# A two-block network on one core: the three layer norms of block two taken token tile by token tile, constants and context loaded beside the second perceptron

**Profiler page.** One profiled execution on the slowest core, in us unless ns is written; L12 is line 12 of the kernel. 1 busy time (PEld: TensorE's weight loads), 2 busy tenths in 40 slices (PEclk: granted clock), 3 DMA queues, 4 the chain that ended last, 5 costly groups with the idle time before them and its releaser, 6 DMA issues.

```text
span 2078.7 us, 25902 instructions
## 1 busy us (share of the span) xinstructions
PE 1841.4 (89%) x9550; PEld 1495.5 (72%) x9550; DVE 1316.8 (63%) x2467; ACT 756.7 (36%) x1173; POOL 38.4 (2%) x35
## 2 busy tenths in 40 slices
PE   4998979999999954999999997787899789998985
PEld 3885558888888824878887885676687568887874
DVE  3775875866876687246555655575785866766334
ACT  4335644432342443334313421325465243333110
POOL 0000000000000000000000000000131000000000
PEclk9999989999999976999999999799999989999997
DMA  4221002345554595234444555122001212223321
GB/s 120 101 93 40 1 18 82 122 151 164 159 166 146 181 188 156 85 118 142 147 145 160 196 192 157 32 81 92 21 1 52 81 51 101 91 92 119 113 91 41
DMA packets 96056, 222.89 MB, mean 107 GB/s; under 512 B 16960, under 2 KB 46272, under 8 KB 95952
## 3 DMA queue, kind: packets, MB, share of 16 engines
q1 hardware_dynamic: 52096, 163.60, 24.6%
q10 hardware_dynamic: 43856, 57.88, 9.0%
HBM read 200.57 MB, written 20.87 MB: 107 GB/s over the span
## 4 chain that ended last, share of the span: by engine, by line
PE 80%; DVE 11%; ACT 4%; issue 2%; DMA 1%; ACTq 1%; DVEq 0%; SPq 0%
PE PS L408 24%; PE PS L409 23%; PE PS L410 23%; PE PS L874 2%; PE PS L858 1%; DVE ST L1807 1%; PE PS L574 1%; DVE mx L1637 1%; PE PS L866 1%; PE PS L558 1%; DVE Sst L1811 1%; DVE Sst L1814 1%; ACTq L927 1%; ACT E L1078 1%; PE PS L504 1%
## 5 line engine op out<-in xcount | busy, mean ns | idle before, releaser
L1413 DVE TENSOR_TENSOR WL<-raw,WH 128x1024 fp32r<-128x1024 f32 x228 | 277.9, 1222 | 368.3 <-ACT WH L971 367.8
L971 ACT CAST WH<-raw 128x1024 fp32r<-128x1024 f32 x228 | 237.9, 1046 | 641.1 <-PE PS L410 585.0
L408 PE MATMUL PS<-XH,WH 128*128 128x512 f32 x928 | 365.3, 394 | 3.8 <-ACT tmp L998 3.1
L410 PE MATMUL PS<-XH,WL 128*128 128x512 f32 x928 | 362.3, 390 | 0.0
L409 PE MATMUL PS<-XL,WH 128*128 128x512 f32 x928 | 362.3, 390 | 0.0
L408 PE MATMUL PS<-WH,AH 128*128 128x512 f32 x688 | 271.2, 394 | 12.2 <-DVE WL L1413 6.8
L410 PE MATMUL PS<-WH,AL 128*128 128x512 f32 x688 | 268.8, 391 | 0.0
L409 PE MATMUL PS<-WL,AH 128*128 128x512 f32 x688 | 268.8, 391 | 0.0
L408 PE MATMUL PS<-WH,XH 128*128 128x512 f32 (+2 forms) x512 | 198.1, 387 | 12.4 <-issue 10.0
L408 PEld LDWEIGHTS PS<-XH,WH 128*128 128x128 f32 x928 | 174.9, 188 | 43.2 <-ACT tmp L998 3.7
L410 PEld LDWEIGHTS PS<-XH,WL 128*128 128x128 f32 x928 | 174.9, 188 | 36.9
(11 more groups left out here) (334 smaller groups left out, 2560.0 us busy)
## 6 DMA issues: line engine op xcount, KB each, us to landing
raw<-units_dram SPq DMA_DIRECT2D x272, 512.0 KB, 3.2
ada_late<-ada_units_dram ACTq DMA_DIRECT2D x48, 512.0 KB, 3.3
wi_scratch<-WIe ACTq DMA_DIRECT2D x16, 512.0 KB, 2.9
ca_scratch<-CAr ACTq DMA_DIRECT2D x32, 256.0 KB, 3.5
WI<-wi_scratch SPq DMA_DIRECT2D x16, 512.0 KB, 7.9
CA<-ca_scratch SPq DMA_DIRECT2D x16, 512.0 KB, 5.1
Tm<-k_scratch SPq DMA_DIRECT2D x8, 512.0 KB, 19.5
bc<-bc_dram ACTq DMA_DIRECT2D x16, 160.0 KB, 2.2
```

The lines of the kernel that those rows point to most:

```text
L408: pe.matmul(o, lh, rh, start=start, stop=False)
L410: return pe.matmul(o, ll, rh, start=False, stop=stop)
L971: nc.scalar.copy(WH[:, (u + n) % SLOTS], raw[:, s]).then_inc(hi_done, 1)
L1413: v.tensor_tensor(WL[:, s], raw[:, (u + n) % 2], WH[:, s].bitcast(F32), ALU.subtract).then_inc(unit_ready, 1)
```

**Timings so far.**

| | before |
|---|---|
| median of 3 runs | 2078.14 us (2077.67 to 2078.94) |
| the profiled execution's own time | 2080.72 us |
| its span in the trace | 2078.7 us |
| TensorE matmul busy | 1841.4 us (89%) |
| VectorE busy | 1316.8 us (63%) |
| ScalarE busy | 756.7 us (36%) |
| mean granted TensorE clock | 0.953 |

**Reference program.**

```python
def second_block(x, c, ctx, c_ctx, ...):
    x, ctx = layer_norm(x), layer_norm(ctx)                    # no gain
    mod = silu(c) @ w_ada + b_ada                              # (1024, 6144)
    sh1, sc1, g1, sh2, sc2, g2 = split(mod, 6)
    ... # modc of c_ctx likewise; keys and values of ctx * (1 + sc1c) + sh1c
    u_l, cq_l, ckv_l, kr_l = mixer_inputs(x * (1 + sc1) + sh1, w_in)
    ... # latent attention over 768 keys; a 31-tap convolution of u_l
    y_l = concatenate([conv_l, attn_l]) @ w_o + b_o
    x_mid = layer_norm(ALPHA * x + g1 * y_l, ln1_g, ln1_b)
    f_l = conv_ffn(x_mid * (1 + sc2) + sh2, w_up, ffn_dw_w, ffn_dw_b, w_down, b_down)
    return layer_norm(ALPHA * x_mid + g2 * f_l, ln2_g, ln2_b)
```

**Change tried.** The last pieces of the second perceptron, of `wo2` and of `down2` are computed token tile by token tile (`chunk_by_tile`, `by_tile`), and each tile is added, normalised and, at the end, stored on its own. The normalisation of a tile's left half goes to ScalarE at the first two ends. `entry` replaces `turn` ahead of the next stage's first two feature tiles, and the context's transposes follow in two halves between feature tiles. The 32 late modulation units are taken in 24 steps instead of 32 and with three buffers instead of four; context rows, constants, their norm and the modulation rows are handled in the steps beside the second perceptron. The gain and bias `ln1` are no longer applied to `h` before `up2`: they are folded into the column factors `MC` of the scaling, and `merge(1)` applies them to `h` for the residual. The diff, cut to its core, without context:

```diff
-ada_late = at("ada_late", R + 64 * KB, [P, 4, D])
+ada_late = at("ada_late", R + 64 * KB, [P, 3, D])
...
+nbias = at("nbias", small + 7136, [P, NT])
...
-Cx = at("Cx", V0 + 48 * KB, [P, 2, D])
+Cx = at("Cx", R + 80 * KB, [P, 2, D])
...
-row1 = at("row1", V0 + 81 * KB, [P, 5, D])
-row2 = at("row2", V0, [P, 5, D])
+row1 = at("row1", V0 + 81 * KB, [P, 3, D])
+row2 = at("row2", V0, [P, 7, D])
...
+late_units = lambda k: range(16 + 4 * (k - 32) // 3, min(16 + 4 * (k - 31) // 3, ADA_UNITS))
...
 # TensorE
-        def entry(ts, u0):
+        def entry(ts, u0, layer_norm=None):
             def turned(k):
                 if k >= 4:
                     pe.wait_ge(ts.lo, ts.base + k - 3)
+                if layer_norm is not None and k == 0:
+                    pe.wait_ge(norm_u, NT * (layer_norm + 2))
+                if layer_norm is not None and k == 4:
+                    pe.wait_ge(ln_done, NT * (layer_norm + 1))
                 for t in range(NT):
-                    m = pe.transpose(psum(4 + k % 4)[:, t * P:(t + 1) * P], h[:, t, k * P:(k + 1) * P], ident[:, :])
+                    m = pe.transpose(psum(4 + (ts.base + k) % 4)[:, t * P:(t + 1) * P], h[:, t, k * P:(k + 1) * P], ident[:, :])
...
+                    if k == 59:
+                        pe.wait_ge(down_add, 28)
+                        late_rows(1)
...
-                    by_tile = not layer and i and c
+                    by_tile = i and c
...
-        pe.wait_ge(down_add, 28)
-        late_rows(1)
-        pe.wait_ge(down_add, 32)
-        pe.wait_ge(ln_done, NT)
-        turn(t_x2, lambda k, t: h[:, t, k * P:(k + 1) * P], KD)
-        turn(t_c2, lambda k, t: Cx[:, t, k * P:(k + 1) * P], KD, 2)
-        pe.wait_ge(t_c2.scaled, t_c2.base + KD)
-        pe.wait_ge(t_x2.lo, t_x2.base + KD)
-        for f in range(8):
-            if f >= 4:
+        pe.wait_ge(mod_evac, 2)
+        entry(t_x2, UNITS["conv_in"], 0)
+        for f in range(2, 8):
+            if f < 4:
+                turn(t_c2, lambda k, t: Cx[:, t, k * P:(k + 1) * P], 4 * f - 4, 2, 4 * f - 8, 4)
+            else:
                 pe.wait_ge(cv_v, f // 2 - 1)
             feature_tile(UNITS["conv_in"] + f, (UNITS["conv_in"] + f) % SLOTS, f % 4, XH, XL)
-        pe.wait_ge(mod_evac, 2)
+        pe.wait_ge(t_c2.scaled, t_c2.base + KD)
...
-            token_chunk(UNITS["wo2"] + 4 * c, 4 * c, XH, XL, ready=cat_ready if c == 0 else None)
-        pe.wait_ge(ln_done, 2 * NT)
-        turn(t_f2, lambda k, t: h[:, t, k * P:(k + 1) * P], KD)
-        pe.wait_ge(t_f2.scaled, t_f2.base + 5 - t_f2.base % 4 + 4 * (t_f2.base % 4 > 0))
+            token_chunk(UNITS["wo2"] + 4 * c, 4 * c, XH, XL, ready=cat_ready if c == 0 else None, last=4 if c else None)
+        chunk_by_tile(UNITS["wo2"] + 4, 4, 4, XH, XL)
+        entry(t_f2, UNITS["up2"], 1)
...
-            token_chunk(UNITS["down2"] + 11 * c, 4 * c, AH2, AL2, kt=FT2)
+            token_chunk(UNITS["down2"] + 11 * c, 4 * c, AH2, AL2, kt=FT2, last=14 if c else None)
+        chunk_by_tile(UNITS["down2"] + 11, 14, 4, AH2, AL2, FT2)
...
 # ScalarE
-                    if k < 32 and k % 2 == 0 and 4 <= k // 2 + 3:
-                        late_load(k // 2 + 3)
-                    if k >= 32 and k - 16 + 3 < ADA_UNITS:
-                        late_load(k - 16 + 3)
+                    if k < 32 and k % 2 == 0 and k:
+                        late_load(k // 2 + 2)
+                    for n in late_units(k - 1) if 33 <= k < 57 else ():
+                        if n + 3 < ADA_UNITS:
+                            late_load(n + 3)
+                    if k == 32:
+                        late_load(18)
                     if k == 33:
                         late_store(0)
+                    if k in (34, 35):
+                        load(Cx[:, k - 34, :], io["ctx"].rearrange("(t p) d -> t p d", p=P)[k - 34], ctx_in)
+                    if k in (36, 37):
+                        a.wait_ge(mod_out, 16 * 8)
...
+                    if 38 <= k < 49:
...
+                        load(dst, io[n], b2_in)
+                    if k == 47:
+                        a.wait_ge(c_ln_mv, 2)
...
+                    if k == 60:
+                        late_store(1)
...
-            if n >= 4:
-                a.wait_ge(mod_sum, 4 * min(n - 3, 16) + 2 * max(n - 3 - 16, 0))
-            a.dma_start(ada_late[:, n % 4], io["ada_units"][n]).then_inc(ada_in[n % 4], 16)
+            if n >= 3:
...
+            a.dma_start(ada_late[:, n % 3], io["ada_units"][n]).then_inc(ada_in[n % 3], 16)
...
-        a.wait_ge(down_add, 32)
...
-        def ln_root(i):
-            a.wait_ge(ln_mv, NT * (i + 1))
-            nc.scalar.activation(rstd[:, :], mv[:, :, 1], ACT.Sqrt, bias=eps_ln[:, :]).then_inc(ln_rt, 1)
...
+        def ln_root(i, t):
+            a.wait_ge(ln_mv, NT * i + t + 1)
+            nc.scalar.activation(rstd[:, t:t + 1], mv[:, t, 1:2], ACT.Sqrt, bias=eps_ln[:, :]).then_inc(ln_rt, 1)
+        def exit_tile(i, t):
+            ln_root(i, t)
+            a.wait_ge(norm_inv, 2 + NT * i + t + 1)
+            nc.scalar.activation(h[:, t, 0:512], h[:, t, 0:512], ACT.Identity, scale=ss[:, t:t + 1], bias=nbias[:, t:t + 1]).then_inc(norm_u, 1)
+        for t in range(NT):
+            exit_tile(0, t)
         a.wait_ge(b2_set, 1)
-        scaled(t_x2, KD, lambda k: MC[:, 0, 8 + k:9 + k], lambda k: MC[:, 0, k:k + 1])
-        scaled(t_c2, KD, lambda k: MC[:, 1, 8 + k:9 + k], lambda k: MC[:, 1, k:k + 1], n=CTX)
+        scaled(t_x2, KD, lambda k: MC[:, 0, 8 + k:9 + k], lambda k: MC[:, 0, k:k + 1], bank=4)
+        hi(UNITS["conv_in"] + 2, 2)
...
+        for i, n in enumerate(("ln1_g", "ln1_b")):
...
-        hi(UNITS["wo2"] + 4, 8)
-        ln_root(1)
-        scaled(t_f2, KD, lambda k: MC[:, 0, 32 + k:33 + k], lambda k: MC[:, 0, 24 + k:25 + k], to_natural=True)
+        hi(UNITS["wo2"] + 4, 6)
+        for t in range(NT):
+            exit_tile(1, t)
+        scaled(t_f2, KD, lambda k: MC[:, 1, 24 + k:25 + k], lambda k: MC[:, 1, 32 + k:33 + k], to_natural=True, bank=4)
+        hi(UNITS["up2"] + 2, 2)
...
+        for i, n in ((0, io["b_down"]), (1, mod_dram[0, 5 * D:6 * D]), (2, io["b_ada_row"][5 * D:6 * D]), (3, io["ln2_g"]), (4, io["ln2_b"]), (5, io["ln1_g"]), (6, io["ln1_b"])):
             load(row2[:, i, :], n.partition_broadcast(P), row2_in)
         hi(UNITS["down2"] + SLOTS, 22 - SLOTS)
-        ln_root(2)
         for t in range(NT):
+            ln_root(2, t)
...
 # VectorE
+        def aggregated(i, t):
+            stats(t, 1)
+            order.wait()
+            v.bn_aggr(mv[:, t, :], bst[:, t].rearrange("p a b -> p (a b)")).then_inc(ln_mv, 1)
+            v.wait_ge(ln_mv, NT * i + t + 1)
+        def inverse_of_root(i, t):
+            v.wait_ge(ln_rt, NT * i + t + 1)
+            step(v.reciprocal(ss[:, t:t + 1], rstd[:, t:t + 1]))
+        def exit_tile(i, t):
+            aggregated(i, t)
+            inverse_of_root(i, t)
+            v.scalar_tensor_tensor(out=nbias[:, t:t + 1], in0=mv[:, t, 0:1], scalar=-1.0, in1=ss[:, t:t + 1], op0=ALU.mult, op1=ALU.mult).then_inc(norm_inv, 1)
+            v.tensor_scalar(h[:, t, 512:D], h[:, t, 512:D], mv[:, t, 0:1], ss[:, t:t + 1], ALU.subtract, ALU.mult).then_inc(ln_done, 1)
+        def final_tile(t):
+            aggregated(2, t)
+            step(v.scalar_tensor_tensor(out=h[:, t, :], in0=h[:, t, :], scalar=mv[:, t, 0:1], in1=row2[:, 3, :], op0=ALU.subtract, op1=ALU.mult))
+            inverse_of_root(2, t)
+            v.scalar_tensor_tensor(out=h[:, t, :], in0=h[:, t, :], scalar=ss[:, t:t + 1], in1=row2[:, 4, :], op0=ALU.mult, op1=ALU.add).then_inc(fin_n, 1)
...
-                        modulation(k - 16, 0, 1)
-                        modulation(k - 16, 1, 1)
+                        for n in late_units(k) if k < 56 else ():
+                            modulation(n, 0, 1)
+                            modulation(n, 1, 1)
+                    if k == 44:
+                        v.wait_ge(ctx_in, 32)
+                        for t in range(2):
+                            for q in range(2):
...
+                    if k == 50:
+                        v.wait_ge(c_ln_rt, 1)
...
+                        for t in range(2):
+                            step(v.tensor_scalar(Cx[:, t, :], Cx[:, t, :], mvc[:, t, 0:1], ctxr[:, 1, t:t + 1], ALU.subtract, ALU.mult))
+                    if k == 53:
+                        v.wait_ge(b2_in, 16 * 13)
+                        for r in range(2):
+                            step(v.tensor_tensor(MC[:, r, 0:16], MC[:, r, 0:16], MB[:, 0:16], ALU.add))
+                        v.tensor_scalar(MC[:, :, 8:16], MC[:, :, 8:16], 1.0, None, ALU.add).then_inc(b2_set, 1)
...
+                        if i and c and layer:
+                            v.wait_ge(down_add, 28 + t + 1)
+                            exit_tile(0, t)
+                        elif i and c:
...
-        def ln(i, gains=None, done=ln_done):
-            order.wait()
-            for t in range(NT):
...
-        ln(0)
```

(188 more changed lines are left out.)

17 lines of the change are left out of this document (5 added, 12 removed).

**Predicted.** Bound by TensorE waiting where three stages of block two end in whole-row layer norms; savings of 20, 9, 8 and 14.6 us, about 52 us, nearly all on the path, give 2026 us, range 2010 to 2042.

**Outcome.** Change in run time: -2.4%.

| | before | after |
|---|---|---|
| median time | 2078.54 us | 2028.52 us |
| ratio to before | 1 | 0.9756 (0.974 to 0.9773) |
| profiled execution's own time | 2080.72 us | 2027.89 us |
| its span | 2078.7 us | 2025.8 us |
| TensorE matmul busy | 1841.4 us | 1836.0 us |

The account below looks back on a forecast made before the run.

Parts of the forecast that it names:

- End one: Last matmul of the second perceptron to the next stage's first, a 38.4 us hole: moved loads and tile-wise norm save 20 us.
- the hole between the last matmul and the next stage's first: After the second perceptron: about 3 us norm, 2 first split, 9 for 32 transposes, 4.5 for 16 of the context stay.
- End two: Behind `wo2`, TensorE waits 22.2 us for normalised rows; VectorE already late, four tiles of some 3 us left: 9 us saved.
- The gap in front of the second half of the down weights: In `down2`, the 6.8 us wait for the down weights goes, with some slow matmuls behind it: 8 us saved.
- The end: From 2052.8 us to the span's end, 25.9 us: one tile's merge and norm, 5 us, plus 6.3 remain; 14.6 us saved.
- The way it could have gone wrong: Second perceptron's evictions come late, 2.5 us lost in each of 24 steps, 60 us, giving 2087 us; slower had chance 0.04.

**Why the prediction was right, and where its terms were off.**

The kernel went from 2078.5 to 2028.5 us because TensorE no longer stands idle at three ends of stages. Read between the same instructions in the two profiled traces (marks that the change leaves in place), the time shrank by 20.1 us at the first end, by 8.9 at the second and by 8.5 and 16.5 around the third, and 1.1 us were lost in the stretches between: 52.9 us in all. The prediction said 52 us, from 20, 9, 8 and 14.6. That the sum fits so well is in part luck: at the first end two wrong terms cancelled, and at the second 1.4 us came from TensorE's clock, which the forecast didn't count. Taking single parts back confirms where most of it comes from:

- **End one, forecast 20 us, measured 20.1.** With the constants, the context rows and their norm loaded and worked up at the end again, the kernel took 2040.1 us, 11 us more, and the time up to the mark in the next stage grew by 13.3 us, give or take the 3 us by which that mark moved between executions that leave this end alone. So more than half of this saving is the ScalarE queue's issues, a table load of 1.28 us and the context's work, which now stand beside matmuls. With TensorE's tile order taken back there, the wait ahead of the transpositions grew from 4.0 to 8.1 us; the mark came some 2.6 us later, which isn't clear of that spread. The rest, some 4 us, wasn't taken apart.
- Its terms were off in both directions and cancelled. The prediction left 18.5 us in the hole between the last matmul and the next stage's first, 13.5 of them for transpositions. The hole shrank from 38.4 to 7.3 us and not to 18.5: most transpositions run between matmuls, where four take 0.44 us at a granted clock of 1.00 and not the 1.13 us they were priced at, read at 0.50. Two of these 31 us went to the eight matmuls of the late modulation rows, which stood in the hole and now run ahead of the perceptron's last matmul. So the first matmul came at 1293.5 us against 1322.7, 29 us earlier by the clock of the two traces, and 9 of these were lost again before the mark. Some 4 of the 9 are the transpositions that moved there. The rest is what the prediction did not count, a new wait: 4.5 us for the fifth feature tile, whose gate factor ScalarE makes only after context tiles, three loads, two casts and a table load, and matmuls at 0.43 instead of 0.23 us behind it. Work moved off one hole made the next consumer early and put ScalarE's order on the path. That wait stood at 4.4 to 4.7 us in every variant measured; removing it wasn't tried. The Trainium skill, "ScalarE: Activation LUTs", section "What ACT_TABLE_LOAD costs", gives about 1283 ns for the load of a table and about 1380 ns for a drain; the trace has 1.28 us and the sigmoid 0.01 us behind it, so here the first agrees and the second isn't seen.
- **End two, forecast 9 us, measured 8.9, of which 1.4 are clock and not waiting.** The reason given, that VectorE is late and only its own work counts, held: with TensorE's tile order taken back there the time up to the next mark grew by 0.7 us. What the prediction didn't name is which work. With all four of the next stage's first weights put between the merges of left and right half again, the kernel took 2033.7 us and the wait grew by 6.8 us. So the saving is two weight units whose slots come free only as TensorE ends, moved out from ahead of four tiles' merges. That leaves 1 us at most for the folded norm vectors; folding alone wasn't run.
- **The gap in front of the second half of the down weights, forecast 8 us, measured 8.5.** With VectorE taking these weights behind the merges, TensorE waited 9.6 us and the part of the trace around it grew by 11.9 us, the difference being matmuls at the lower clock. That order is somewhat harsher than the one before the change, which waited 6.8 us.
- **The end, forecast 14.6 us, measured 16.5.** One tile's merge and norm were put at 5 us and took 5.2. The time behind the last VectorE pass was left at 6.3 us and took 4.1, and that is the 2 us. Of them 1.3 are ScalarE's queue: before, it was still issuing the earlier tiles' stores as VectorE ended, and now the last tile's two stores go out at once. With TensorE's tile order taken back, the time from VectorE's first pass behind the last matmul to the end was 24.8 us instead of 9.3, and the kernel took 2043.7 us, so nearly all of the saving is this order.
- **The way it could have gone wrong** was that ScalarE's and VectorE's extra work beside the second perceptron would delay its evictions, by 60 us at worst. Nothing came of it: from the same weight remainder near 996 us to the same one near 1258 us both traces took 262.0 us, and TensorE has no wait from 1000 us to the perceptron's last matmul in either.

**What to carry to other kernels.**

Where a stage ends in a norm over whole rows, look at which engine's queue the end hangs on before reordering the matmuls: token-tile order gave 15 us where VectorE followed TensorE tile by tile, 4 us of waiting where it nearly kept up, and less than 1 us where VectorE was already late. Loads and constants that any later stage needs belong beside the matmuls ahead of the end; here they were worth 11 to 13 us with the context's work, and the two longest of their issues took 0.45 and 0.65 us there instead of 3.62 and 2.39. After such a change look at the next wait downstream, which the earlier start exposes.

**What the runs showed of the hardware.**

- A half-row VectorE pass that waits for the one before it came every 0.72 us (2017.22 to 2017.94), where merges of several tiles, interleaved so that neighbours don't depend on each other, came every 0.60 us before the change (2053.54 to 2054.13). The Trainium skill, "VectorE: DVE Perf Modes", section "The TRN2 errata", has a formula for a pass of two fp32 operands that gives 691 ns at 512 elements; the passes here last 0.69 us, which agrees, and the 0.60 us are neighbours that overlap. Tile by tile a pass costs that much more.
- Waits of 4.0 and 4.5 us were followed by stretches at a granted clock of 0.50 (1.2 GHz) and 0.65 in the mean, with 512-column passes at 0.43 us. The Trainium skill, "TensorE: Matmul & The Clock Gate", part 1 (the clock gate), gives 426.7 ns for such a pass at the lower level, which agrees, and 215.7 ns at the upper one, where the chain here has 0.23 us.
- The same load held the ScalarE queue for very different times. In a row of 15 before the change, the first of two like column loads with scattered elements took 0.45 us to issue, the second 3.62, the modulation's bias behind them 2.39 and each of the ten constants after that 0.45 or 0.46. Issued apart, with other work between them, the two column loads took 0.45 us each and the bias 0.65, while one of the ten took 1.11. So 3.62 us isn't the price of that load by itself; what sets it wasn't tried.
